# Eight places for whole weight slabs in the second layer's expert stage, and the gate row multiplied at the eviction of expert results

### Which function is being tuned?

```python
D_MODEL, SEQ, CTX_LEN, DEPTH = 1024, 256, 256, 2
N_EXPERTS, TOP_K, D_EXPERT = 16, 2, 512

def grouped_moe(h, router_w, router_b, wg, wu, wd):
    ...
    combine = jnp.sum(jax.nn.one_hot(idx, N_EXPERTS, dtype=jnp.float32) * w[..., None], axis=1)
    y = jnp.zeros((N, h.shape[1]), jnp.float32)
    for e in range(N_EXPERTS):
        a = jax.nn.silu(h @ wg[e]) * (h @ wu[e])
        y = y + combine[:, e:e + 1] * (a @ wd[e]).astype(jnp.float32)
    return y.astype(h.dtype)

for l in range(DEPTH):
    ...
    xl = xl + ga1 * (jnp.concatenate([oa, ob, oc], axis=-1) @ w_out[l])
    h2 = modulate(rms_norm(xl, norm2_g[l]), sh2, sc2)
    ...
    m = grouped_moe(h2.reshape(B * T, D), router_w, router_b, moe_w_gate[l], moe_w_up[l], moe_w_down[l])
    xl = xl + ga2 * m.reshape(B, T, D)
```

### What was edited?

Four edits. The weight slabs of the second layer's expert stage get eight places: a fourth stretch of `arena`, and the other half of `ring`; the small tiles move from `ring` to the first three rows of `mod`, and the four sorted row tiles are first read to the second half of `ring`. Four loads are issued after the mixer instead of three, then one when the router's logits are under way, one when the last modulation slab is used, one behind the four row tiles, and one when those are turned. The expert results of the second layer are evicted from PSUM by VectorE with a product by the gate row (`mod[:, 3]`), in two halves of 64 partitions, instead of by a ScalarE copy; the last combination then has two passes a tile. The dummy run before the second layer's transposes has 120 products instead of 80. The last rounding remainder of the first input slab (`in_rest(1, 1)`) moves from the end of the first layer into the scales of the second.

```diff
-        xe_s = [arena[:, 4608 + D * t:4608 + D * t + D] for t in range(4)]
         flat = ring[:].rearrange("p a b -> p (a b)")
-        xc = flat[:, SLAB:SLAB + 1024].rearrange("p (b k s) -> p b k s", b=2, k=KD)
...
-        whole = ([arena[:, 9216 + SLAB * i:9216 + SLAB * i + SLAB] for i in range(3)]
-                 + [actT[:].rearrange("p a b -> p (a b)"), rows[:].rearrange("p a b -> p (a b)"), flat[:, 0:SLAB]])
+        xe_s = [flat[:, SLAB + D * t:SLAB + D * t + D] for t in range(4)]
+        take = cut(mod[:].rearrange("p a b -> p (a b)"), 0)
+        xc = take(1024).rearrange("p (b k s) -> p b k s", b=2, k=KD)
+        sgl_s, act_s = take(512), take(512)
+        y_s = take(1024).rearrange("p (b n) -> p b n", b=2)
+        acT = arena[:, 20992:21504].rearrange("p (b k s) -> p b k s", b=2, k=KF)
+        whole = ([arena[:, 4608 + SLAB * i:4608 + SLAB * i + SLAB] for i in range(4)]
+                 + [actT[:].rearrange("p a b -> p (a b)"), flat[:, 0:SLAB], rows[:].rearrange("p a b -> p (a b)"), flat[:, SLAB:2 * SLAB]])
...
                     sp.wait_ge(S["omix"], NT + tiles_of(1))
-                    for i in range(3):
+                    for i in range(4):
                         whole_loaded(i)
                     slabs(RING_LOOP[1])
                     sp.wait_ge(S["lpt"], NT + tiles_of(1))
-                    whole_loaded(3)
+                    whole_loaded(4)
+                    sp.wait_ge(S["slab_used"], RING_LOOP[1])
+                    whole_loaded(5)
                     sp.wait_ge(S["scat"], 16 * 2 * (NT + tiles_of(1)))
                     for t in range(4):
                         sp.dma_start(xe_s[t], X_s[t * P:(t + 1) * P, :]).then_inc(es[t], 16)
-                    whole_loaded(4)
-                    sp.wait_ge(S["slab_used"], RING_LOOP[1])
-                    for i in range(5, len(SLABS)):
-                        if i >= 6:
-                            e, m = SLABS[i - 6]
-                            sp.wait_ge(S["c_dn" if m == 2 else "c_gu"], e + 1)
+                    whole_loaded(6)
+                    sp.wait_ge(S["x_tile"], sorted_tiles(0) + 4)
+                    whole_loaded(7)
+                    for i in range(8, len(SLABS)):
+                        e, m = SLABS[i - 8]
+                        sp.wait_ge(S["c_dn" if m == 2 else "c_gu"], e + 1)
                         whole_loaded(i)
...
-                    kept_busy(0, 80)
+                    kept_busy(0, 120)
...
-                    def y_kept(e):
-
-                        act.wait_ge(S["c_dn"], e + 1)
-                        if e >= 2:
-                            act.wait_ge(S["ystore"], STORED + 32 * (e - 1))
-                        copy(y_s[:, e % 2, :], ps[4 + e % 2]).then_inc(S["y_a"], 1)
...
-                for i in range(nt2):
+                for i in range(nt2 if l == 0 else 0):
                     act.wait_ge(gats[i], 32 * (l + 1))
                     A(yg[:, i, 0, :], yg[:, i, 0, :], ACT.Copy, scale=wts[:, 0, i:i + 1]).then_inc(S["comb_a"], 1)
...
                     E.step(v.tensor_scalar(ss[:, 0:n], ss[:, 0:n], 1.0 / D, EPS, ALU.mult, ALU.add), "rstd_d")
+                    if split:
+                        in_rest(1, 1)
                     E.next("rstd_p")
...
+                    def y_kept(e):
+
+                        dve.wait_ge(S["c_dn"], e + 1)
+                        if e >= 2:
+                            dve.wait_ge(S["ystore"], STORED + 32 * (e - 1))
+                        for h in range(2):
+                            hs = slice(64 * h, 64 * h + 64)
+                            last = v.tensor_tensor(y_s[hs, e % 2, :], ps[4 + e % 2][hs, :], mod[hs, 3, 512 * h:512 * h + 512], ALU.mult)
+                        last.then_inc(S["y_d"], 1)
...
                             gated(e + 1)
                         if e + 2 < NE:
                             rows_taken(e + 2)
+                        y_kept(e)
...
-                if l == 0:
-                    in_rest(1, 1)
+                for i in range(nt2 if l else 0):
+                    dve.wait_ge(gats[i], 32 * (l + 1))
+                    xt = x_sb[:, 2 * i, :]
+                    for c in range(2):
+                        E.step(v.scalar_tensor_tensor(out=xt, in0=yg[:, i, c, :], scalar=wts[:, c, i:i + 1], in1=xt,
+                                                      op0=ALU.mult, op1=ALU.add), "comb" if c else "vstep")
```

More of the change, by code:

```diff
@@ L163, in build @@
         y_e = take(D)
-        wtmp, junk2 = arena[:, 0:512], arena[:, 8192:9216]
+        wtmp, junk2, junk3 = arena[:, 0:512], arena[:, 8192:9216], arena[:, 1024:2048]
         lparts = arena[:, 512:1024].rearrange("p (b t) -> p b t", b=4)
@@ L174, in build @@
         xT_s = arena[:, 0:KD * (4 * P + SHORT)].rearrange("p (k n) -> p k n", k=KD)
-        xe_s = [arena[:, 4608 + D * t:4608 + D * t + D] for t in range(4)]
         flat = ring[:].rearrange("p a b -> p (a b)")
-        xc = flat[:, SLAB:SLAB + 1024].rearrange("p (b k s) -> p b k s", b=2, k=KD)
-        acT = flat[:, SLAB + 1024:SLAB + 1536].rearrange("p (b k s) -> p b k s", b=2, k=KF)
-        sgl_s, act_s = flat[:, SLAB + 2048:SLAB + 2560], flat[:, SLAB + 2560:SLAB + 3072]
-        y_s = flat[:, SLAB + 3072:SLAB + 4096].rearrange("p (b n) -> p b n", b=2)
-        whole = ([arena[:, 9216 + SLAB * i:9216 + SLAB * i + SLAB] for i in range(3)]
-                 + [actT[:].rearrange("p a b -> p (a b)"), rows[:].rearrange("p a b -> p (a b)"), flat[:, 0:SLAB]])
+        xe_s = [flat[:, SLAB + D * t:SLAB + D * t + D] for t in range(4)]
[6 more added lines that the diff above has]
+                 + [actT[:].rearrange("p a b -> p (a b)"), flat[:, 0:SLAB], rows[:].rearrange("p a b -> p (a b)"), flat[:, SLAB:2 * SLAB]])
         SLABS = [(0, 0), (0, 1)]
@@ L341, in build @@
         ml = [sem(f"s_expert_slab{i}") for i in range(6)]
+        ws = [(s, 16 * NE) for s in ml] + [(S[n], 16 * NT) for n in ("xl0", "xl1")]
         class Eng:
@@ L463, in whole_loaded @@
                         src = wts_e[m][e].rearrange("(p k) n -> p (k n)", k=KF if m == 2 else KD)
-                        sp.dma_start(whole[i % 6], src).then_inc(ml[i % 6], 16)
+                        sp.dma_start(whole[i % 8], src).then_inc(ws[i % 8][0], 16)
                     sp.wait_ge(S["omix"], NT + tiles_of(1))
-                    for i in range(3):
+                    for i in range(4):
                         whole_loaded(i)
@@ L613, in _ @@
                     for e in range(NE):
-                        pool.wait_ge(S["y_a"], NE + e + 1)
+                        pool.wait_ge(S["y_d"], NE + e + 1)
                         at = pool.value_load(offs[0:1, e:e + 1], min_val=0, max_val=4 * P)
@@ L1082, in landed @@
                         i = SLABS.index((e, m))
-                        pe.wait_ge(ml[i % 6], 16 * (NE + i // 6 + 1))
-                        return whole[i % 6].rearrange("p (k n) -> p k n", k=KF if m == 2 else KD)
+                        landed_in, loads = ws[i % 8]
+                        pe.wait_ge(landed_in, loads + 16 * (i // 8 + 1))
+                        return whole[i % 8].rearrange("p (k n) -> p k n", k=KF if m == 2 else KD)
                     def gate_up(e):
@@ L1109, in down @@
                         if e >= 2:
-                            pe.wait_ge(S["y_a"], NE + e - 1)
+                            pe.wait_ge(S["y_d"], NE + e - 1)
                         w = landed(e, 2)
@@ L1125, in _ @@
                         down(e)
-                    pe.wait_ge(S["y_a"], 2 * NE)
+                    pe.wait_ge(S["y_d"], 2 * NE)
                 GB, X0, D1 = 0, 4, 7
@@ L1345, in _ @@
                     E.next("xdone")
-                    E.step(A(junk2, x_sb[:, (i if l == 0 else 2 * i), :], ACT.Square, accum_out=ss[:, i:i + 1]), "sqs")
+                    E.step(A(junk3, x_sb[:, (i if l == 0 else 2 * i), :], ACT.Square, accum_out=ss[:, i:i + 1]), "sqs")
                 htile = [0]
@@ L1473, in _ @@
                             gate_silu(e + 1)
-                        y_kept(e)
                 GB = 0
@@ L1541, in _, with row_scales @@
                 nt2 = NT if l == 0 else SEQ // P
-                def row_scales(n):
+                def row_scales(n, split=False):
                     E.next("sqs", n)
                     E.step(v.tensor_scalar(ss[:, 0:n], ss[:, 0:n], 1.0 / D, EPS, ALU.mult, ALU.add), "rstd_d")
+                    if split:
+                        in_rest(1, 1)
                     E.next("rstd_p")
@@ L1557, in _ @@
                     mod_out(0, 1)
-                row_scales(NT)
+                row_scales(NT, l == 1)
                 for i in range(NT):
@@ L1961, in _ @@
                             dve.wait_ge(O["y"], e * nj + (j + 1))
-                            v.tensor_copy(long_y[:, 0:512], ps[D0][:]).then_inc(O["yh"], 1)
-                            v.tensor_copy(long_y[:, 512:1024], ps[D1][:]).then_inc(O["ye"], 1)
```

(6 more changed lines are left out.)

### What did one profiled run look like?

One profiled execution on the slowest core, in us unless ns is written; L12 is line 12 of the kernel. 1 busy time (PEld: TensorE's weight loads), 2 busy tenths in 40 slices (PEclk: granted clock), 3 DMA queues, 4 the chain that ended last, 5 costly groups with the idle time before them and its releaser, 6 DMA issues.

```text
span 1297.6 us, 14779 instructions
## 1 busy us (share of the span) xinstructions
PE 1084.8 (84%) x5678; PEld 737.8 (57%) x5678; DVE 684.6 (53%) x873; ACT 503.8 (39%) x648; POOL 189.6 (15%) x186
## 2 busy tenths in 40 slices
PE   4899979879988899999999668878789597888872
PEld 3688835555456788888887657754454432222320
DVE  0536297792154599999997455566943310000012
ACT  2533246630032788888885344234502110000001
POOL 0001070531003000000000202053600100000001
PEclk9899979998997999999999879889999799999996
DMA  9331335224136799999995603053555589999993
GB/s 380 151 130 66 121 155 195 99 97 194 66 148 244 272 376 415 389 410 395 397 399 233 244 21 149 33 204 130 195 194 216 238 350 427 426 428 428 426 413 114
DMA packets 39673, 323.33 MB, mean 249 GB/s; under 512 B 4768, under 2 KB 7072, under 8 KB 15792
## 3 DMA queue, kind: packets, MB, share of 16 engines
q1 hardware_dynamic: 32272, 297.14, 57.2%
q0 software_dynamic: 7328, 25.20, 5.0%
HBM read 300.28 MB, written 22.05 MB: 248 GB/s over the span
## 4 chain that ended last, share of the span: by engine, by line
PE 32%; DMA 17%; DVE 12%; issue 6%; ACT 3%; POOL 2%; SPq 0%; POOLq 0%; ACTq 0%; DVEq 0%; PEldq 0%
PE banks L1031 15%; DMA actT<-in_moe_w_up 11%; PE banks L1094 6%; DVE arena L1501 3%; PE banks L940 2%; DMA arena<-in_moe_w_down 2%; DMA ring<-in_w_in 1%; PE banks L790 1%; PE banks L788 1%; DVE arena L1703 1%; DVE w_lo L1861 1%; POOL expert_in L601 1%; PE banks L1114 1%; DMA arena<-expert_in 1%; DMA expert_out<-ring 1%
## 5 line engine op out<-in xcount | busy, mean ns | idle before, releaser
L1861 DVE TENSOR_TENSOR w_lo<-arena,w_hi 128x2048 fp32r<-128x2048 f32 x96 | 215.9, 2285 | 16.0 <-ACT w_hi L1163 15.9
L1163 ACT ACTIVATE w_hi<-arena 128x2048 fp32r<-128x2048 f32 x96 | 183.9, 1919 | 56.2 <-DMA arena<-in_moe_w_up 14.9
L1031 PE MATMUL banks<-w_hi,xs 128*128 128x512 f32 x512 | 165.5, 394 | 0.6 <-DVE xs L1867 0.6
L1094 PE MATMUL banks<-arena,ring 128*64 128x512 f32 x272 | 124.6, 649 | 13.1 <-DMA actT<-in_moe_w_up 10.5
L1163 ACT ACTIVATE arena<-banks 128x512 f32<-128x512 f32 (+3 forms) x108 | 60.2, 569 | 165.8 <-PE banks L921 28.0
L1936 DVE COPY ring<-banks 128x256 f32<-128x256 f32 x16 | 6.8, 425 | 194.3 <-PE banks L1103 194.3
L1031 PEld LDWEIGHTS banks<-w_hi,xs 128*128 128x128 f32 x512 | 96.4, 188 | 20.2 <-DVE xs L1867 0.8
L1031 PE MATMUL banks<-w_lo,xs 128*128 128x512 f32 x256 | 99.8, 390 | 0.0
L940 PE MATMUL banks<-ring,actT 128*128 128x512 f32 x192 | 85.8, 608 | 1.9 <-ACT actT L1163 1.3
L1031 PE MATMUL banks<-w_hi,acs 128*128 128x512 f32 x256 | 84.7, 398 | 2.5 <-DVE acs L1879 1.8
L1094 PE MATMUL banks<-ring 128*64 128x512 f32 x112 | 59.5, 693 | 21.8 <-DMA arena<-in_moe_w_up 21.8
(11 more groups left out here) (228 smaller groups left out, 2062.1 us busy)
## 6 DMA issues: line engine op xcount, KB each, us to landing
ring<-in_w_mod SPq DMA_DIRECT2D x20, 2048.0 KB, 7.5
arena<-in_moe_w_gate SPq DMA_DIRECT2D x32, 1024.0 KB, 7.3
arena<-in_moe_w_up SPq DMA_DIRECT2D x32, 1024.0 KB, 7.8
arena<-in_moe_w_down SPq DMA_DIRECT2D x32, 1024.0 KB, 6.6
arena<-in_moe_w_gate SPq DMA_DIRECT2D x9, 2048.0 KB, 18.5
ring<-in_w_in SPq DMA_DIRECT2D x8, 2048.0 KB, 7.2
arena<-in_moe_w_up SPq DMA_DIRECT2D x8, 2048.0 KB, 21.3
actT<-in_moe_w_up SPq DMA_DIRECT2D x8, 2048.0 KB, 23.0
```

The costliest lines, as they stand in the source:

```text
L1031: last = mm(bank, act2[:, a, ka, :], w[b][:, k, 512 * h:512 * h + 512], start=(ka == 0 and a + b == 0), stop=(ka == kk - 1 and a == 1))
L1094: last = mm(ps[e % 2][64 * m:64 * m + 64, :], xc[:, e % 2, k, :], w[m][:, k, :], start=(k == 0), stop=(k == KD - 1))
L1163: return A(o, i, ACT.Copy)
L1861: v.tensor_tensor(w_lo[:, i % 6], raw[:, i % 6, :], w_hi[:, i % 4].bitcast(f32), ALU.subtract).then_inc(S["w_rest"], 1)
```

### How fast was the old version?

| | before |
|---|---|
| measured, median of three | 1299.35 us |
| profiled execution | 1299.31 us |
| its span in the profile | 1297.6 us |
| TensorE busy | 1084.8 us (84%) |
| VectorE busy | 684.6 us (53%) |
| ScalarE busy | 503.8 us (39%) |
| read from device memory | 300.28 MB |
| DMA rate over the span | 248 GB/s |

### What was expected?

The prediction took the second layer's expert stage to be bound by the transfer of its weights, at 427 GB/s. It summed 1299.4 - 10.2 + 1.6 - 3.3 - 2 = 1285.5 us, range 1281 to 1290 us.

### Did it help?

Faster: a run takes 0.8% less time than it did.

The changed kernel took 1292.25 us (median of nine runs, 1287.02 to 1303.67) against 1304.2 us for the kernel before (nine runs, 1295.58 to 1307.32): a ratio of 0.992 with a 95% interval of 0.9895 to 0.9944, which is 10.4 us (7.3 to 13.7). The two medians are 12 us apart. The profiled execution of the changed kernel took 1287.02 us, its span is 1284.9 us, 12.7 us under the 1297.6 us of before. Both profiled executions are near the fast end of what their kernel's runs measured.

The account below looks back on a forecast made before the run.

Parts of the forecast that it names:

- The slab term: Second layer's expert stage: two more slabs loaded before the stream restarts, so it ends two slabs sooner, -10.2 us.
- The tail: End of the second layer: later last expert results through VectorE evictions, +1.6 us; last combination with two passes a tile, -3.3 us.
- The boundary: Transposes at the second layer's start: longer dummy run holds the clock for part of them, -2 us, from 0 to -5.
- The level it was subtracted from: Time of the whole kernel before the change, taken as 1299.4 us, from which the terms were summed.
- The strongest way to no gain: Fourth slab, ahead of the last modulation slabs, delays the router by 5.1 us; TensorE drops to half clock; then 1299 us.

### Why the prediction missed its range, and what it had right

The main cause of the measured outcome is the two more places for weight slabs. The expert stage is bound by the transfer of its weights, at 427 GB/s before and after, and each slab that is loaded before the first gate and up products end is one less in the stream behind them. With six, seven and eight places in the otherwise same kernel, from the first to the last gate and up products it took 217.3, 212.1 and 207.2 us: about 5.1 us a place. With the two new places left unused and every other edit kept, the kernel took 1304.53 us against 1303.8 us of before (ratio 1.0014, 0.9998 to 1.003): the gain was gone. With the two places alone, and none of the other edits, it took 1294.16 us against the same 1303.8 us, 7.8 us less by the ratio (4.3 to 11.5). So the mechanism was forecast rightly. What failed are two numbers of the sum: the 2 us that the edits at the layer boundary were to give, and the level that the sum was taken from.

- **The slab term, -10.2 us: right.** It was worked out as two slabs of 5.1 us, from a wait that came every 30.6 us for six slabs. The stage took 206.7 to 207.2 us in five kernels with eight places and 216.9 and 217.3 us in two with six, a difference of the means of 10.2 us. It could have failed if the early loads had held up something else; the time from the output projection to the first expert products is 76.1 to 77.1 us with any number of places, so it didn't. The Trainium skill says in "DMA: Bandwidth & Descriptors", section "Where 436 GB/s comes from", that the ports of the on-chip memory top out at 435.2 GB/s. The trace agrees, with 427 GB/s through the whole stage. The same section puts a core's limit on transfers from device memory at about 358 GB/s, half of what two cores share. The trace doesn't agree with that as a limit here, where one core runs: it drew 427 GB/s, and the measurement decides. At 427 GB/s with the engines full, fewer bytes behind the restart were what could shorten the stage.
- **The tail, +1.6 and -3.3 us: right.** The +1.6 us was for the later last results, which VectorE now evicts in two halves: from the start of the last gate and up products to the first operation of the last combination that is on the chain it took 30.2 us before and 32.0 us after, +1.8. The -3.3 us was for the shorter combination: from there to the end it took 11.9 us before and 8.3 us after, -3.6. Together it is 42.1 and 40.4 us, -1.7 us as forecast; over all profiles, with the last products' clock taken out, -1.8 us. With the gate row's edit undone the last combination is again a ScalarE scale and six VectorE passes for the two tiles, instead of four passes of 1.28 to 1.30 us.
- **The boundary, -2 us: wrong.** The step read: the longer dummy run ends 3 us before the transposes instead of 12, and the clock may hold for a part of them. It ended 5.0 us before them: the 40 products more took 8.8 us, where half of the 20.3 us that the 80 took before would have been 10.2, and the transposes started 0.8 us later. They started at 0.50 of the full clock all the same. They took 5.8 us and before 6.5, but the four profiles with 120 dummies have 5.4 to 6.5 us and the three with 80 have 5.3 to 6.5, so even that isn't the dummies' doing. In its place the runs showed a cost that the prediction had put at nothing: the rounding remainder now runs on VectorE while GpSimd takes its power step, and that step took 3.15 us instead of 1.05 in all four profiles with the move and 1.04 to 1.05 us in all four without it. The normed rows started 4.8 us after the last combination pass instead of 3.6. From that pass to the products of h's remainder it took 22.6 us before and 22.1 us after; over seven profiles the two edits show no gain, and among those with the same clock behind the transposes they cost 1.2 to 1.7 us. With the remainder back in its old place and 136 dummies instead of 120, the idle time ahead of the transposes was 0.5 us, the clock 1.00, and the same stretch 19.0 us, in one profile; with 80 dummies and nothing else changed it was 22.0 us. So the mechanism was real, and the dummy run was too short for it. On the power step, the Trainium skill says in "SBUF — State Buffer", section "SBUF: two separate sides", that VectorE and GpSimd share one pair of ports. By the same section, where a VectorE operation has two inputs in that memory and a GpSimd operation reads from it too, the one that starts first holds the pair to its end, and the other one is blocked. The trace agrees: the remainder starts at 750.34 us and takes 2.29 us, the power step starts at 750.39 us and ends 0.9 us after the remainder, about its own undisturbed length of 1.05 us. That the two disturb each other is shown; that it is by the ports no run here shows.
- **The level it was subtracted from: wrong by 4.9 us.** The sum, -13.9 us, was taken from 1299.35 us, the median of three runs between 1295.58 and 1304.2. Over nine runs, those three among them, the same kernel's median is 1304.2 us, and over 21 other runs 1303.8 us. From 1304.2 us the sum gives 1290.3 us; the measured median is 1292.25 us. Of the 6.75 us between 1285.5 and 1292.25 us, 4.9 are the level and 1.9 the sum, about the boundary's 2 us. The split is by medians; by the ratio the gain is 10.4 us (7.3 to 13.7), so how much of the sum came in the timed runs isn't known to 2 us, and that it was the boundary that lacked is read from the traces. The range of 1281 to 1290 us left no room for a baseline that had itself ranged over 9 us, and so missed the result by 2 us.
- **The chance of 0.83 for a gain of over 1%: too high.** The sum was 1.07% of the kernel, so one missed term of 2 us was enough to bring it near or under 1%; the measured gain is 0.8% (0.56% to 1.05%).
- **The strongest way to no gain didn't happen.** It was that the fourth slab, queued ahead of the last modulation slabs, delays the router and what follows. It delayed nothing: from the output projection's products to the first expert products it took 76.7 us before and 76.1 us after.

What stays open: with six places the gate row's edit should have left the kernel 1.8 us under the one before, and it measured 0.7 us over it by medians, which the boundary's loss covers in part at most; and which part of the first layer makes runs of one kernel differ by some 10 us wasn't looked into.

### What carries over to other kernels?

Where a stage is bound by a stream of transfers and its places are all full before the first one is freed, while the queue idles, an additional place is worth one slab's transfer time, and that can be computed from the trace before any edit: here 5.1 us was forecast, and 5.2 and 4.9 us were measured for the seventh and the eighth. By the same argument it stops when the idle time ahead of the stage is used up; no run here has more than eight places. Work that is moved into another engine's wait isn't free when it stretches the instruction that is waited for: compare that instruction's own duration before and after, here 1.05 and 3.15 us. And a dummy run that is to hold the clock is to be read from the trace at its end: here one that ended 5.0 us before its transposes gave nothing, and one that ended 0.5 us before them had them at the full clock and 2.0 us shorter. Last, a forecast of 1% needs a level that is known better than 1%: three runs of the kernel before were 4.9 us off in their median.

### What did the runs show of the hardware that was not expected?

- Four of the five profiled kernels with eight places took 8.78 us for their last gate and up products, which take 7.09 us at the full clock; the granted clock of the kernel with the gate row undone was 0.81 from 1243 to 1252 us, the mean of a part at half clock and the rest at the full one. Both kernels with six places had 7.09 us there. The changed kernel's own profile had 7.09 us too, so its span is up to 1.7 us shorter than another execution's may be.
- Between the products of h's remainder and the output projection, where no kernel here differs in its work, the time is either 187.3 to 187.7 us or 190.2 to 190.4 us, nothing between. At the upper level are the kernel before (six places), the one with seven and the changed one (eight), at the lower one another with six and four with eight, so the edits don't choose it, and what does is open; a reader of single spans would have taken these 2.8 us for an effect.
